# Attention turned to rows of queries, with four changes of order around it, in an eight-core HGRN2 and sliding-window trunk

## The chip, the cores and the metric

The kernel runs as one program on all 8 cores of one Trainium2 chip. No core talks to another; each makes the 128 rows of the output that are its own from its own copy of the inputs. The metric is the device time in microseconds (us) of the slowest core.

## The reference, cut to what matters

The sequence has 1024 tokens of width 1024. Layer 0 is an HGRN2 mixer (8 heads, a gated linear recurrence) and a squared-ReLU MLP; then one shared K/V is made; layer 1 is a sliding-window attention with sinks and another MLP; at the end there is an RMS norm. Each sublayer is modulated by shift, scale and gate vectors that come from `c_act @ ada_w` (14 vectors of 1024).

```python
# attention of layer 1, per chunk of 64 queries, 128 keys, 16 query heads on 4 K/V heads
s = einsum('bnqhgd,bnkhd->bhgnqk', q, k_band) * 64 ** -0.5      # masked
p = softmax(concatenate([s, sink], -1), -1)[..., :-1]
o = einsum('bhgnqk,bnkhd->bnqhgd', p, v_band).reshape(B, T, 1024)
y = o @ w_o
x = x + g1 * y
# every modulation vector: c_act @ ada_w + ada_b
# gates of the recurrence (zf) and values (zi) for all tokens:
zq, zf, zi, zg = split(h @ w_in)
```

## The kernel before, in words

**Units and splitting.** Weights come from HBM in 176 units of 128x1024 float32 (512 KB), in the order of their use (PARTS: f0, i0, f1, i1, q, g, out, w1, w2, kv, sq, so, m1, m2). SyncE sends for them (L444) in that order, as a ring slot is free: 7 slots (4 before part q, as 3 are lent), each free when the unit seven (four) before has its low part. ScalarE rounds each unit to w_hi (L543), VectorE makes w_lo = raw - w_hi (L884), and TensorE takes three products instead of one (hi*hi, lo*hi, hi*lo) for every product, at L1307. w_hi and w_lo have 5 slots (SPLIT); ScalarE may write unit v when TensorE has freed unit v - 5 (the list `released`, by the semaphore w_free or the one that ends a part). `hi_upto(u)` on ScalarE and `lo_upto(u)` on VectorE do all units up to u at the place where they stand in the engine's program. Every engine's program is an order written out by hand, and each engine does its own in order.

**Modulation tiles.** The 14 vectors are 112 tiles of 128x1024 (512 KB each). GpSimd sends for tiles 16 to 111 (L506) as slots come free, VectorE multiplies and sums one with one instruction (L891, about 1.2 us). Where VectorE does how many is a table at L53: ADA_GATES for the two gate stages, ADA_VALUES for the eight tiles of each value stage (used twice), ADA_QUERIES, ADA_W2 for the eight output tiles of w2, ADA_Q1 for the two halves of the query projection. Up to tile ADA_BEFORE - 1 there are 6 slots, 3 of them lent from the weight ring, later 3. The weight units q + 4, q + 5 and q + 6 wait on SyncE until the last modulation tile in their lent slot is done.

**First gate stage (f0).** Tokens come in 8 tiles of 128. For each of the 8 slices k of the width VectorE and ScalarE make the normed, modulated h of all tokens (L428, L580, L582), and TensorE then does the step k of all GATES_TOGETHER = 8 token tiles, in 8 PSUM banks; all 8 tiles end with k = 7. Then ScalarE takes Abs, Exp and, four tiles at a time, Ln (L598, L600, L608), VectorE makes log f (L988, L992) and the running sums (L977), TensorE the arguments of the decay (`args`), ScalarE the decayed keys (L620). VectorE's `lo_upto` of this stage stands behind the modulation tiles of the first half.

**Value stages (i0, i1).** Eight token tiles each by `token_tile`, with a state update between; VectorE does the modulation tiles of ADA_VALUES and stands before its last one in `lo_upto` for the next part's units, whose w_hi waits for the slots that the last value tile frees.

**Queries, gates, spans.** SyncE sends for the table `spans_raw` (L480, 736 KB) just ahead of unit q + 5, behind unit q + 4. ScalarE turns it to `spans` (L688) after the copies of the keys, and TensorE waits for it before part q (L1307 by way of `query_gate` and `span_sums`).

**Attention.** 16 heads in 4 groups a of 4. TensorE: scores (`att_scores`, bank<-kTa,qT), the turn of p (`att_turn`, L1580, bank<-consts,p_b), output (`att_out`, bank<-pT,va): here the stationary operand is the 64 columns of va of a head, the moving one the 128 columns of pT, and the output comes as head dimension by query. VectorE: mask and maximum (`maxima`, L1217 to L1228), sum and reciprocal (`sums`, L1234 to L1238). ScalarE: Exp (`exps`, L818), copies of the turned p (`turned`, L823, L824), w_hi-like rounding of the heads (`heads_hi`, L828); VectorE their low part (`heads_lo`, L1242). GpSimd multiplies p by the reciprocal (L522) before the turn. When all four groups are through, TensorE does the 8 units of so (`wide`), VectorE then makes y times gate and the sum (L1263, L1265).

## Time and profile before

| what | us |
|---|---|
| timed runs | 770.93 median of 3 (769.87 to 788.24) |
| the profiled execution | 778.56 |
| its span on the slowest core (core 2) | 776.7 |
| spans of all cores | 755.9 to 776.7 |
| TensorE busy | 661.1 (85%) |
| VectorE busy | 575.8 (74%) |
| ScalarE busy | 405.7 (52%) |
| GpSimd busy | 68.7 (9%) |
| HBM read | 165.35 MB, 214 GB/s over the span |

The profile names the engines PE (TensorE; PEld is its weight load), DVE (VectorE), ACT (ScalarE), POOL (GpSimd), SPq (SyncE's queue). A timeline row gives start and length in us, engine, line, instruction, out<-in and the shapes, the number of instructions merged, and in brackets how long the engine had stood idle before it and what ended that. A matmul in float32 counts as two records. A row of windows gives the stretch and its length, then busy us and number of instructions of PE, PEld, DVE, ACT and POOL, the granted TensorE clock (1.00 is the full one), the busy share of the DMA engines and GB/s. All rows are of core 2 where nothing else is said.

### The profile page before, as it was taken

The page shows a single profiled execution, that of the slowest core. Times are in us where ns is not written, and L with a number is a line of the kernel's source. Part 1 is how long each engine was busy: PE and PEld are TensorE (multiplying, and loading weights), DVE is VectorE, ACT ScalarE, POOL GpSimd, SP SyncE. Part 2 cuts the span into 40 slices and gives each one's busy share as a digit, 9 for nine tenths or more (in the row PEclk, how much of TensorE's full clock was granted, in tenths as well). Part 3 has the DMA queues.
Part 4 walks back from the last instruction along what each step waited for, and adds up shares of the span by engine and source line. Part 5 has one row for each costly group of instructions (what it writes and reads, how often), then busy time and mean ns, then how long its engine had stood idle before and what let it go on. Part 6 is the DMA issues. An engine that isn't in the chain of part 4 may idle for free.

```text
span 776.7 us, 9583 instructions; the slowest of 8 cores (755.9 to 776.7 us)
## 1 busy us (share of the span) xinstructions
PE 661.1 (85%) x3520; PEld 565.6 (73%) x3520; DVE 575.8 (74%) x914; ACT 405.7 (52%) x602; POOL 68.7 (9%) x116
## 2 busy tenths in 40 slices
PE   3179688999999959887877999999969658699995
PEld 1068556788777859886777999999958447488784
DVE  1798259767888545696668899988867565799795
ACT  4564662133561248621555666654545645688772
POOL 0000002313213200000000000011100130000000
PEclk9679899999999989997978999999988769799998
DMA  8987065979759865340125577899983593599820
GB/s 256 331 277 242 14 212 172 322 279 328 247 168 306 321 229 168 131 133 32 29 70 160 162 221 234 226 295 331 325 320 109 152 387 89 177 326 359 292 115 27
DMA packets 45486, 166.50 MB, mean 214 GB/s; under 512 B 4944, under 2 KB 5072, under 8 KB 45440
## 3 DMA queue, kind: packets, MB, share of 16 engines
q1 hardware_dynamic: 31280, 114.24, 44.7%
q0 software_dynamic: 14160, 51.65, 20.2%
q8 instruction: 28, 0.46, 0.3%
q14 instruction: 18, 0.15, 0.1%
HBM read 165.35 MB, written 0.52 MB: 214 GB/s over the span
## 4 chain that ended last, share of the span: by engine, by line
PE 49%; issue 19%; DVE 15%; DMA 10%; ACT 4%; POOL 1%; SPq 1%; ACTq 0%; DVEq 0%; POOLq 0%
PE bank L1307 48%; DMA raw<-in_weights 6%; DMA ada_raw<-in_ada 4%; DVE w_lo L884 3%; DVE e_b L1028 2%; DVE ada_raw L891 1%; DMA spans_raw<-in_spans 1%; ACT w_hi L543 1%; POOL p_b L522 1%; DVE bank L992 1%; SPq L458 1%; DVE a_own L1062 1%; DVE xn L1145 0%; DVE lf_ring L988 0%; DVE hl L1141 0%
## 5 line engine op out<-in xcount | busy, mean ns | idle before, releaser
L884 DVE TENSOR_TENSOR w_lo<-raw,w_hi 128x1024 fp32r<-128x1024 f32 x176 | 211.3, 1220 | 49.5 <-ACT w_hi L543 47.2
L1307 PE MATMUL bank<-w_hi,h 128*128 128x512 f32 x640 | 205.9, 403 | 19.9 <-DVE h L428 16.0
L543 ACT ACTIVATE w_hi<-raw 128x1024 fp32r<-128x1024 f32 x176 | 184.3, 1056 | 52.0 <-PE bank L1307 25.9
L1307 PEld LDWEIGHTS bank<-w_hi,h 128*128 128x128 f32 x640 | 121.7, 193 | 49.6 <-issue 20.5
L1307 PE MATMUL bank<-w_lo,h 128*128 128x512 f32 x320 | 127.3, 398 | 0.0
L1307 PE MATMUL bank<-hl,w_hi 128*128 128x384 f32 x288 | 89.4, 380 | 9.2 <-DVE hl L1141 9.2
L891 DVE CUSTOM_DVE_ANT_0 ada_raw<-ada_raw,cact 128x1024 f32<-128x1024 f32 x60 | 72.1, 1222 | 17.5 <-DMA ada_raw<-in_ada 16.8
L1307 PE MATMUL bank<-hl,w_lo 128*128 128x192 f32 x288 | 74.7, 259 | 0.0
L1307 PE MATMUL bank<-hid,w_hi 128*128 128x384 f32 x256 | 72.9, 359 | 0.0
L1307 PEld LDWEIGHTS bank<-w_lo,h 128*128 128x128 f32 x320 | 61.5, 192 | 13.8
L1307 PEld LDWEIGHTS bank<-hl,w_hi 128*128 128x128 f32 x288 | 56.7, 197 | 11.2 <-issue 9.8
L1307 PE MATMUL bank<-hid,w_lo 128*128 128x192 f32 x256 | 64.1, 250 | 0.0
L506 POOL DMA_DIRECT2D ada_raw<-in_ada x57 | 30.8, 540 | 349.4 <-DVE ada_sum L891 349.4
L1307 PEld LDWEIGHTS bank<-hl,w_lo 128*128 128x128 f32 x288 | 58.1, 202 | 0.0
L658 ACT ACTIVATE t_b<-bank 128x192 f32<-128x192 f32 x68 | 22.5, 331 | 62.2 <-PE bank L1307 62.2
L891 DVE CUSTOM_DVE_ANT_0 raw<-raw,cact 128x1024 f32<-128x1024 f32 x39 | 46.6, 1222 | 7.4 <-DMA raw<-in_ada 7.2
L1307 PE MATMUL bank<-h,w_hi 128*128 128x384 f32 x128 | 40.8, 382 | 11.8 <-ACT spans L688 8.9
L1307 PEld LDWEIGHTS bank<-hid,w_lo 128*128 128x128 f32 x256 | 48.9, 191 | 0.0
L1307 PEld LDWEIGHTS bank<-hid,w_hi 128*128 128x128 f32 x256 | 48.1, 188 | 0.0
L647 ACT ACTIVATE v_ring<-bank 128x512 f32<-128x512 f32 x12 | 7.2, 597 | 65.1 <-PE bank L1307 65.1
L1307 PE MATMUL bank<-w_hi,hid 128*128 128x512 f32 x128 | 39.8, 392 | 1.5 <-DVE w_lo L884 1.5
L1307 PEld LDWEIGHTS bank<-h,w_hi 128*128 128x128 f32 x128 | 25.8, 201 | 13.0 <-issue 9.1
(236 smaller groups left out, 1043.5 us busy)
## 6 DMA issues: line engine op xcount, KB each, us to landing
raw<-in_weights SPq DMA_DIRECT2D x176, 512.0 KB, 5.7
ada_raw<-in_ada POOLq DMA_DIRECT2D x57, 512.0 KB, 7.7
raw<-in_ada POOLq DMA_DIRECT2D x39, 512.0 KB, 7.2
x_all<-in_xT SPq DMA_DIRECT2D x8, 512.0 KB, 10.4
ada_h<-in_ada SPq DMA_DIRECT2D x8, 512.0 KB, 18.1
raw_h<-in_weights SPq DMA_DIRECT2D x1, 2560.0 KB, 9.6
ada_raw<-in_ada SPq DMA_DIRECT2D x3, 512.0 KB, 17.8
ada_raw<-in_weights SPq DMA_DIRECT2D x1, 1536.0 KB, 13.0
```

The source lines that it names most:

```text
L458: eng.dma_start(x_all[:, k, :], xT[k]).then_inc(x_in[k], 16)
L506: eng.dma_start(ada_place(t), ada[t]).then_inc(ada_in[ada_slot(t)], 16)
L522: eng.tensor_tensor(p_b[:, m, :], p_b[:, m, :], stat[:, 7, m].rearrange("p (s o) -> p s o", o=1) .broadcast_to([P, 4, KEYS]), ALU.mult).th ...
L543: eng.activation(w_hi[:, v % SPLIT, :], raw_place(v), ACT.Copy).then_inc(hi_done, 1)
L647: eng.activation(value_tile(n, gc), value_bank(g, n), ACT.Copy).then_inc(v_done, 1)
L658: eng.activation(t_b[:, i % 2, :], product_bank(i)[:, OWN:2 * OWN], ACT.Copy).then_inc(pa_t, 1)
L884: eng.tensor_tensor(w_lo[:, v % SPLIT, :], raw_place(v), w_hi[:, v % SPLIT, :].bitcast(f32), ALU.subtract).then_inc(lo_done, 1)
L891: eng.tensor_tensor_reduce(out=ada_place(a), in0=ada_place(a), in1=cact[:, 0, :], scale=1.0, scalar=0.0, op0=ALU.mult, op1=ALU.add, accum_ ...
L992: eng.tensor_tensor(gate_bank(g, n), gate_bank(g, n), f, ALU.subtract).then_inc(lnk_done, 1)
L1028: ins = eng.tensor_tensor(spans4[:, :, :, side, :], spans4[:, :, :, side, :], src[:, :, :, side, :], ALU.mult)
L1062: eng.copy_predicated(a_own[:, m, :], mask_own(j).rearrange("p (o n) -> p o n", o=1) .broadcast_to([P, 4, P]), heads4(bank[so % 4], P)).th ...
L1307: return eng.matmul(o, a, b, start=start, stop=stop, skip_group_check=loose)
```

## The change

Five things are changed.

1. GATES_TOGETHER is 6: six token tiles of the first gate stage step through k together, the tiles 6 and 7 follow with `token_tile`; the slots of w_hi are freed in the last of them.
2. Eight modulation tiles are done earlier: ADA_VALUES has four more (done in both value stages), ADA_W2 four fewer, ADA_Q1 none. ADA_BEFORE goes from 94 to 102, and with it what GpSimd and SyncE wait for.
3. The spans' DMA stands ahead of unit q + 4 and not behind it.
4. Attention by rows of queries: `att_out` takes pT as stationary and va as moving operand, so that the output comes as query by head dimension. VectorE multiplies it by the reciprocal (`normalised`), TensorE turns it back (`rows_turn`), and `heads_hi` and `heads_lo` read the turned half of the bank. GpSimd's four multiplications of p are gone; `att_turn` waits for the exponentials.
5. The units of so are done in pieces between the groups (`so_steps`); the orders of ScalarE and VectorE are written out anew, and the w_hi and w_lo of so 0 to 3 (and w_hi of so + 4) are made ahead of the attention.

```diff
--- before.py
+++ after.py
@@ -51,7 +51,7 @@
 ADA_GATES, ADA_VALUES, ADA_QUERIES, ADA_W2, ADA_Q1 = (
-    ((0, 3, 2), (12, 8, 3)), (1, 3, 3, 3, 4, 4, 4, 3), (0,) * KT, (3, 3, 2, 2, 2, 2, 0, 0), (2, 2))
+    ((0, 3, 2), (12, 8, 3)), (2, 4, 4, 4, 4, 4, 4, 3), (0,) * KT, (3, 3, 2, 2, 0, 0, 0, 0), (0, 0))
 ADA_BEFORE = ADA_TILES - sum(ADA_W2) - sum(ADA_Q1)
@@ -70,7 +70,7 @@
 BATCH = 4
-GATES_TOGETHER = TILES
+GATES_TOGETHER = 6
@@ -244,6 +244,7 @@
         xt = in_zone("xt", 26, [P, D])
+        o_rows = in_zone("o_rows", 14, [P, 4, 2 * P])
         o_hl1 = in_zone("o_hl1", 0, [P, KT, 2, P], f32r)
@@ -293,7 +294,8 @@
         q_ready, q_out, qt_ready, qt_done = (sem(n) for n in ("q_ready", "q_out", "qt_ready", "qt_done"))
-        as_ready, as_step, sm_step, as_exp, as_norm = (sem(n) for n in ("as_ready", "as_step", "sm_step", "as_exp", "as_norm"))
+        as_ready, as_step, sm_step, as_exp, ot_ready, on1_done = (
+            sem(n) for n in ("as_ready", "as_step", "sm_step", "as_exp", "ot_ready", "on1_done"))
         pt_ready, pt_done, pv_ready, oh_done, ol_done = (
@@ -474,7 +476,7 @@
                     eng.dma_start(stage[:, :], masks_in).then_inc(tables_in, 16)
-                if u == PARTS["q"] + SPLIT:
+                if u == PARTS["q"] + RAW_EARLY:
@@ -514,13 +516,6 @@
-            eng.wait_ge(a_zero, 2)
-            for a in range(4):
-                m = slice(4 * a, 4 * a + 4)
-                eng.wait_ge(sm_step, 3 * a + 3)
-                eng.tensor_tensor(p_b[:, m, :], p_b[:, m, :], stat[:, 7, m].rearrange("p (s o) -> p s o", o=1)
-                                  .broadcast_to([P, 4, KEYS]), ALU.mult).then_inc(as_norm, 1)
@@ -806,6 +801,8 @@
                     gate_row(0)
+                    hi_upto(PARTS["so"] + 3)
+            for gq in range(2):
                 eng.wait_ge(qt_ready, gq + 1)
@@ -824,17 +821,23 @@
             def heads_hi(a):
-                eng.wait_ge(pv_ready, a + 1)
-                eng.activation(o_hl1[:, 2 * a:2 * a + 2, 0, :], heads4(bank[6 + a % 2][:, 0:2 * P], P), ACT.Copy)\
+                eng.wait_ge(ot_ready, a + 1)
+                eng.activation(o_hl1[:, 2 * a:2 * a + 2, 0, :], heads4(bank[6 + a % 2][:, 2 * P:4 * P], P), ACT.Copy)\
                    .then_inc(oh_done, 1)
-            hi_upto(PARTS["so"] + 2)
+            hi_upto(PARTS["so"] + 4)
             exps(0)
-            for a in range(4):
-                if a < 3:
-                    exps(a + 1)
-                turned(a)
-                heads_hi(a)
+            exps(1)
+            turned(0)
+            exps(2)
+            turned(1)
+            exps(3)
+            heads_hi(0)
+            turned(2)
+            heads_hi(1)
+            turned(3)
+            heads_hi(2)
+            heads_hi(3)
             u0 = PARTS["so"]
@@ -1239,18 +1242,34 @@
                 eng.wait_ge(oh_done, a + 1)
-                eng.tensor_tensor(o_hl1[:, 2 * a:2 * a + 2, 1, :], heads4(bank[6 + a % 2][:, 0:2 * P], P),
+                eng.tensor_tensor(o_hl1[:, 2 * a:2 * a + 2, 1, :], heads4(bank[6 + a % 2][:, 2 * P:4 * P], P),
                                   o_hl1[:, 2 * a:2 * a + 2, 0, :].bitcast(f32), ALU.subtract).then_inc(ol_done, 1)
+            def normalised(a):
+                eng.wait_ge(pv_ready, a + 1)
+                eng.wait_ge(sm_step, 3 * a + 3)
+                of_tile = lambda ap: ap.rearrange("p (j h n) -> p j h n", j=2, h=2)
+                eng.tensor_tensor(of_tile(o_rows[:, a, :]), of_tile(bank[6 + a % 2][:, 0:2 * P]),
+                                  stat[:, 7, 4 * a:4 * a + 4].rearrange("p (h j o) -> p j h o", h=2, o=1)
+                                  .broadcast_to([P, 2, 2, HALO]), ALU.mult).then_inc(on1_done, 1)
+            lo_upto(PARTS["so"] + 3)
             maxima(0)
-            for a in range(4):
-                if a < 3:
-                    maxima(a + 1)
-                sums(a)
-                if a < 3:
-                    lo_upto(PARTS["so"] + a)
-            for a in range(3):
-                heads_lo(a)
+            maxima(1)
+            sums(0)
+            maxima(2)
+            sums(1)
+            maxima(3)
+            normalised(0)
+            sums(2)
+            normalised(1)
+            heads_lo(0)
+            sums(3)
+            normalised(2)
+            heads_lo(1)
+            normalised(3)
+            heads_lo(2)
             lo_upto(PARTS["so"] + SPLIT - 1)
@@ -1363,12 +1382,7 @@
                                 ins.then_inc(z_ready, 1)
-                        if k in (1, 3, 5):
-                            ins.then_inc(w_free, 1)
                     eng.wait_ge(const_in, 16)
-                    args(1)
-                    args(2)
-                    args(3)
                 for n in range(GATES_TOGETHER if g == 0 else 0, TILES):
@@ -1643,7 +1657,7 @@
             def att_turn(a):
-                eng.wait_ge(as_norm, a + 1)
+                eng.wait_ge(as_exp, a + 1)
                 if a == 0:
@@ -1658,27 +1672,37 @@
                 wait(eng, ol_done, a - 1)
-                for half in range(2):
-                    for jj in range(2):
-                        j = 2 * a + jj
-                        hd = (2 * (j // 4) + half) * HALO
-                        o = bank[6 + a % 2][HALO * half:HALO * half + HALO, jj * P:(jj + 1) * P]
+                for jj in range(2):
+                    for half in range(2):
+                        hd = (2 * ((2 * a + jj) // 4) + half) * HALO
+                        at = jj * P + half * HALO
+                        o = bank[6 + a % 2][:, at:at + HALO]
                         s = 4 * a + 2 * half + jj
-                        mm(o, va[:, 0, hd:hd + HALO], pT0[:, s, :], True, False)
-                        ins = mm(o, va[:, 1, hd:hd + HALO], pT1[:, s, :], False, True)
+                        mm(o, pT0[:, s, :], va[:, 0, hd:hd + HALO], True, False)
+                        ins = mm(o, pT1[:, s, :], va[:, 1, hd:hd + HALO], False, True)
                 ins.then_inc(pv_ready, 1)
+            def rows_turn(a):
+                eng.wait_ge(on1_done, a + 1)
+                for jj in range(2):
+                    ins = turn(bank[6 + a % 2][:, (2 + jj) * P:(3 + jj) * P], o_rows[:, a, jj * P:(jj + 1) * P])
+                ins.then_inc(ot_ready, 1)
...
                 att_scores(a)
-            for a in range(4):
-                att_turn(a)
-                if a == 0:
-                    att_scores(3)
-                att_out(a)
-            def wide(part, n, lhs, ready, between=None):
-                for b in range(n):
+            att_turn(0)
+            att_scores(3)
+            att_out(0)
+            att_turn(1)
+            att_out(1)
+            rows_turn(0)
+            att_turn(2)
+            att_out(2)
+            rows_turn(1)
+            def wide(part, n, steps, lhs, ready, between=None):
+                for b in steps:
                     u = PARTS[part] + b
@@ -1692,10 +1716,21 @@
                         ins.then_inc(w_free, 1)
-                ins.then_inc(y_ready, 1)
+                if b == n - 1:
+                    ins.then_inc(y_ready, 1)
+            def so_steps(*steps):
+                wide("so", KT, steps, lambda k: (o_hl1[:, k, 0, :], o_hl1[:, k, 1, :]),
+                     lambda k: eng.wait_ge(ol_done, k // 2 + 1))
+            att_turn(3)
             eng.wait_ge(as_step, 6 * 4)
-            wide("so", KT, lambda k: (o_hl1[:, k, 0, :], o_hl1[:, k, 1, :]), lambda k: eng.wait_ge(ol_done, k // 2 + 1))
+            so_steps(0, 1)
+            att_out(3)
+            rows_turn(2)
+            so_steps(2, 3)
+            rows_turn(3)
+            so_steps(4, 5, 6, 7)
             gate_row(1)
@@ -1719,7 +1754,7 @@
-            wide("m2", FF_TILES, lambda f: (hid1[:, f, 0, :], hid1[:, f, 1, :]),
+            wide("m2", FF_TILES, range(FF_TILES), lambda f: (hid1[:, f, 0, :], hid1[:, f, 1, :]),
                  lambda f: wait(eng, mhid, f // 4 + 1 if f % 4 == 0 else 0), lambda: hidden_turn(7))
...
 def kernel(**inputs):
```

## Rows read from the trace of the kernel before

**Rows 1.** Cores: span and mean granted TensorE clock.
```profile
core 2: 776.7 us, clock 0.920
...
core 5: 772.3 us, clock 0.929
```

**Rows 2.** Timelines of TensorE, VectorE and ScalarE, first gate stage: start us, us, instruction.
```profile
43.01 1.19 PE L1307 MATMUL bank<-w_hi,h 128*128 128x512 f32 x2 [16.05 <-DVE h L428]
...
95.86 2.05 PE L1307 MATMUL bank<-lf,consts 128*128 128x512 f32 x2 [6.40 <-ACT k L613]
...
63.81 1.23 DVE L428 TENSOR_TENSOR h<-hf_all,h 128x1024 fp32r<-128x1024 f32 x1
...
73.69 1.23 DVE L428 TENSOR_TENSOR h<-hf_all,h 128x1024 fp32r<-128x1024 f32 x1 [0.29 <-ACT h L582]
...
102.05 1.22 DVE L884 TENSOR_TENSOR w_lo<-raw,w_hi 128x1024 fp32r<-128x1024 f32 x1
...
84.74 0.60 ACT L598 ACTIVATE lf<-bank 128x512 f32<-128x512 f32 x1 [11.14 <-PE bank L1307]
...
111.58 1.06 ACT L543 ACTIVATE w_hi<-raw 128x1024 fp32r<-128x1024 f32 x1 [4.50 <-DMA raw<-in_weights]
```

**Rows 3.** Timelines at the value stages' ends (core 0's last), and one window.
```profile
164.29 1.23 DVE L884 TENSOR_TENSOR w_lo<-raw,w_hi 128x1024 fp32r<-128x1024 f32 x1 [6.51 <-ACT w_hi L543]
...
270.08 1.23 DVE L884 TENSOR_TENSOR w_lo<-raw,w_hi 128x1024 fp32r<-128x1024 f32 x1 [5.43 <-ACT w_hi L543]
...
168.27 0.58 ACT L647 ACTIVATE v<-bank 128x512 f32<-128x512 f32 x1
...
159.94 1.23 DVE L884 TENSOR_TENSOR w_lo<-raw,w_hi 128x1024 fp32r<-128x1024 f32 x1 [2.31 <-ACT w_hi L543]
...
240.00:260.00 20.00, 20.00 (x90) 15.48 (x89) 16.09 (x30) 2.57 (x4) 6.99 (x13) 1.00 1.00 312
```

**Rows 4.** Timelines of SyncE, ScalarE, TensorE at the spans, and a window.
```profile
275.59 0.43 SPq L480 DMA_DIRECT2D spans_raw<-in_spans  x1
...
282.82 1.43 ACT L688 ACTIVATE spans<-spans_raw 128x1472 fp32r<-128x1472 f32 x1 [5.52 <-DMA spans_raw<-in_spans]
...
284.51 0.66 PE L1307 MATMUL bank<-h,w_hi 128*128 128x384 f32 x1 [8.88 <-ACT spans L688]
...
284.50:288.30 3.80, 3.79 (x17) 3.80 (x17) 0.76 (x2) 0.36 (x2) 0.00 (x0) 0.60 1.04 395
```

**Rows 5.** ScalarE's timeline, last three w2 tiles.
```profile
552.77 0.33 ACT L658 ACTIVATE t_b<-bank 128x192 f32<-128x192 f32 x1 [0.19 <-PE bank L1307]
...
561.88 0.33 ACT L658 ACTIVATE t_b<-bank 128x192 f32<-128x192 f32 x1
...
573.36 0.31 ACT L658 ACTIVATE t_b<-bank 128x192 f32<-128x192 f32 x1
```

**Rows 6.** Timelines of the attention, engine by engine.
```profile
613.01 2.93 PE L1307 MATMUL bank<-kTa,qT 64*128 64x192 f32 x16 [1.28 <-ACT qT L811]
...
626.90 1.97 PE L1580 MATMUL bank<-consts,p_b 128*128 128x128 f32 x8 [5.80 <-POOL p_b L522]
...
632.79 1.09 PE L1580 MATMUL bank<-consts,p_b 128*128 128x128 f32 x8
...
647.72 1.58 PE L1307 MATMUL bank<-pT,va 128*64 128x128 f32 x16 [1.16 <-ACT pT L824]
...
649.23 0.74 PE L1307 MATMUL bank<-w_hi,o_hl 128*128 128x512 f32 x2
...
616.93 1.23 DVE L891 CUSTOM_DVE_ANT_0 ada_raw<-ada_raw,cact 128x1024 f32<-128x1024 f32 x1 [6.74 <-DMA ada_raw<-in_ada]
...
661.20 1.22 DVE L1263 TENSOR_TENSOR y<-bank,rows 128x1024 f32<-128x1024 f32 x1 [2.13 <-issue]
...
620.79 1.49 ACT L818 ACTIVATE p_b<-p_b,stat 128x192 f32<-128x192 f32 x4 [3.74 <-DVE stat L1228]
...
624.56 2.29 POOL L522 TENSOR_TENSOR p_b<-p_b,stat 128x768 f32<-128x768 f32 x1 [13.26 <-DVE stat L1238]
```

## The prediction, made before the result was known

> **What bounds the kernel now.** I read the cores first, then the chain of waits, then each engine's timeline in the five stretches that the edits touch. The profiled execution took 778.56 us, the span of its slowest core, 776.7, and 1.9 around it. Core 2 is that core; core 5, the next, ends 4.4 earlier [rows 1]. The median of the timed runs is 770.93, so core 2 carries some 4 to 8 us that a usual execution lacks; where I can tell them I name them. TensorE is busy 85% of the span and for long stretches without a gap. So an edit pays only where TensorE stands still, or works at the low one of its two clock levels (1.2 instead of 2.4 GHz, granted clock 0.5). The reader is to see these places:
> - After the first gate stage TensorE stands 6.4 us for ScalarE's keys [rows 2].
> - After the last value tile it stands 8.9 us for the spans, and starts again at the low level [rows 4].
> - In the last w2 tile it waits for weights that come late [rows 5].
> - In the attention it waits for VectorE and GpSimd [rows 6].
>
> **First gates, 6 + 2.** Today all 8 tiles take a step at each of the 8 k. TensorE starts at 43.01 and ends 6.40 before 95.86, at 89.46. With four cold steps at twice a warm one's length that makes 46.45 / (60 + 4 x 2) = 0.68 us a step. VectorE delivers the k at 42.9, 47.9, 54.0, 58.9, 65.0, 70.0, 73.4 and 74.9 (start plus length of eight rows, of which k = 4 and k = 7 are shown) [rows 2]. With 6 tiles a k costs 4.1 us warm against VectorE's 5 to 6, so TensorE now waits for VectorE: after k = 3 it would be idle from about 63.0 to 65.0, the longest gap. k = 5 ends at 74.1, after k = 6 has come, so from there TensorE is the late one: k = 7 starts at 74.1 + 4.1 = 78.2, and its first tile is ready at 78.9. ScalarE starts on that tile at 84.74 today: 5.8 earlier. Tiles 6 and 7 then take 2 x 8 x 0.68 = 10.9, from 82.3 to 93.2, and the exponentials and logarithms of the first tiles run beside them. That is where the 6.4 of idle time goes. What is late next: VectorE's w_lo of unit 4 at 102.05 sends for unit 8, which ScalarE gets at 111.58 [rows 2], and behind it stand the second logarithms. This chain hangs on VectorE and moves whole, as its three modulation tiles and sums have their inputs by then (the decay arguments of tile 2 end at 93.2 + 3 matmuls of 1.0, half of the cold 2.05 [rows 2], = 96.2, and its sum is due at 96). The slots of w_hi are freed only in the last tile, which ends at 93.2, and are wanted at 99. I take 5.7. Ends: 0, if gaps drop the clock during the stage (the two-us gap is the only one of weight), and 6.4, the whole idle time.
>
> **Eight modulation tiles moved.** Each value stage gets 4 more, each 1.2 us of VectorE and 512 KB. The work of VectorE lies in TensorE's cover. Near the end of both stages VectorE stands before w_lo for 6.51 and 5.43 us on core 2, on core 0 only 2.31 in the first [rows 3]. The transfers set the pace: at 312 GB/s [rows 3] a tile takes 1.7, so 4 tiles 6.7. Behind ScalarE's copy TensorE has some slack of its own: w_lo runs from 164.29 and the last value tile is drained at 168.27 [rows 3]; the next unit is wanted a step pair (1.4) later, so w_lo may start 4.2 later than it does. Cover is 6.5 + 4.2 against 6.7 on core 2; on core 0 6.5 against 6.7. I take 0; ends 0 and 4 (both stages late by 2). GpSimd's zeroing of the score tiles slips behind the last modulations to about 280, long before it is used. The four tiles of the query stage go: the fourth waits 6.74 us for its transfer and holds VectorE until 618.16, while the first scores are there at 613.01 + 2.93/2 = 614.5 [rows 6]. That is 3.7 on core 2 (on the others 0 to 1.1, by the same view). The w2 stage loses 4 of 14 tiles, 2.1 MB or 6.7 us of transfers in a stretch where the transfer engines are busy all the time. Its last tile takes 573.36 - 561.88 = 11.48 against 9.11 for the one before [rows 5], and the sum behind it waits another 0.9 for a late w_lo: 2.4 + 0.9 = 3.3, of which I take 3.0; ends 0 and 3.5.
>
> **Spans a unit sooner.** Today unit q + 4 waits in SyncE's queue for a modulation tile of the last value step, and the spans stand behind it: issued at 275.59, cast by ScalarE at 282.82 after 5.52 of idle time [rows 4]. Now the spans wait only for the last decayed keys, long made by then, and unit q + 4 behind them for a tile that VectorE does before the stage's last w_lo. ScalarE casts as soon as its key copies are done: 5.5 sooner. Also TensorE's idle time shrinks from 8.9 to 3.4. The granted clock over 284.50 to 288.30 is 0.60 [rows 4]; at 1.00 that work is 3.8 x 0.4 = 1.5 shorter. What is late next is VectorE: its modulations, now later by the tiles and the spans' bytes, end at about 280, where its first low part of log f is wanted at 281. I take 5.5 + 1.5 - 0.5 = 6.5; ends 3 and 7.5.
>
> **Attention.** Up to the first turn of p today: 626.90 - 618.16 = 8.7, in which two maxima, a sum and GpSimd's 2.29 lie [rows 6]. Now the turn waits for the exponentials alone: the maxima of group 0 end 2.6 after VectorE starts (618.16 to ScalarE's 620.79), the exponentials take 1.6 [rows 6]: 4.2, so 4.5 are saved. From there to the product with y: 661.20 - 626.90 = 34.3 today. New, TensorE in its order: turns 2.0 + 3 x 1.3, scores of group 3 1.65, four outputs, four pairs of row turns 0.3 each, and the eight units of so that take 661.20 - 649.23 = 12.0 [rows 6]. An output group costs 1.58 warm and today loads 64 stationary columns at a time; now it loads 128, as the turn does at 1.09 / 8 = 0.136 each [rows 6], so 16 x 0.136 = 2.2 (ends 1.6 and 3.2). The sum is 2.0 + 3.9 + 1.65 + 8.8 + 1.2 + 12.0 = 29.6. Idle between: 1 after turn 1 and 1 after turn 2, both for ScalarE's copies, and 1.8 before unit so + 5, whose w_hi stands behind the last heads' copy on ScalarE: 33.4, which saves 0.9. The new hops (a multiplication of about 0.4 and a row turn) are covered by the turns and by units 0 to 3, which TensorE does between the groups. Together 4.5 + 0.9 = 5.4, less 0.3 for hand-overs: 5.1; ends 0 and 10.
>
> In the Trainium skill, "TensorE: Matmul & The Clock Gate", section "LDWEIGHTS (loading the stationary operand)", the time of a load goes by its number of columns. By that rule the loads of an output group double, and if they are all that counts a group takes 3.2, four of them 4 us more than in my sum, and this stage saves 1. No row here shows the new shape.
>
> **Sum.** 5.7 + 0 + 3.7 + 3.0 + 6.5 + 5.1 = 24.0 against the profiled 778.56: 754.6. Of this the 3.7 and 2 of the 3.0 belong to core 2 of that execution. A usual execution saves 5.7 + 6.5 + 5.1 + some 2.5 = 19.8. From the median: 770.93 - 19.8 = 751.
>
> **Rivals.**
> 1. Half of it comes. The wins sit in front of resources that are nearly full: the value stages' transfers take back 4, gaps in the first gates keep the low clock and the gain is 2, the attention gives 1. 770.93 - 2 - 6.5 - 1 - 2.5 + 4 = 763. For it: transfers at a share of 1.00 in the value stages, core 0's 2.31 [rows 3], the attention's turns at either clock level (1.97 and 1.09) [rows 6]. Against: the cover counted above.
> 2. Slower, by the value stages. If a tile's transfer takes r and not 1.7 us, as all eight cores read more at once, the 22 tiles behind a stage's first six are late: VectorE, which comes to its w_lo at 164.29 - 6.51 = 157.8 today [rows 3], comes at 157.8 + 4r + 18 (r - 1.7) and is wanted at 168.5. It decides from r = 1.9; at 2.7 each stage loses 18 and the sum is 770.93 - 20 + 36 = 787. Against: SyncE sends almost nothing in these stretches, and 1.7 is held today with the transfers as full as they can be.
> 3. The attention gains all that its waits hold: TensorE stays at the high level through it, 10 instead of 5.1: 746.
>
> **How the numbers follow.** Forecast (747 to 755) 0.55, rival 3 0.13, rival 1 0.28, rival 2 0.04. A change under 2%, 15.4 us, is about what a measurement of this kernel can't tell from none. Faster by over 2% means under 755.5: the forecast, rival 3 and a little of rival 1, 0.70; within 2% 0.27; slower 0.03. The range holds the forecast, rival 3 down to 744 and rival 1 up to 762.
>
> **What would show it.** First gates: ScalarE's first Abs at about 79, TensorE's arguments at 93 with no wait, unit 8's w_hi at 106. Values: VectorE's wait before w_lo near 0, no gap in TensorE at the stage's end. Spans: cast right behind the key copies, TensorE's gap 3.4 at level 1.00. w2: eight tiles of 9.1. Attention: the first maxima as soon as scores are there, the first turn 4.2 later, y 33.4 after it. The forecast fails if TensorE shows waits for w_lo at the end of a value stage, or if the gates' start moves by less than 4.

## The result, and the profile after

The kernel after took 775.64 us (median of 7 runs, 773.62 to 831.11); the forecast was 751.0, range 744 to 762. The kernel before, run beside it, took 769.87 to 824.47 in seven executions (median 788.24). The ratio of 1.006, 95% interval 1.0039 to 1.008, sets the three fast executions of before (769.87 to 771.58) against three of the kernel after that pass for fast only because both halves of the chip hold slowed cores: each has four to six cores at a lowered clock, and none of the seven executions of the kernel after is without such cores. So the change made nothing faster, and the lowered clock is the reason.

The cores of the profiled execution (774.46 us):

```profile
core 0: 750.8 us, clock 0.930
core 1: 746.1 us, clock 0.949
...
core 6: 769.0 us, clock 0.912
core 7: 772.4 us, clock 0.900
```

Cores 0 and 1 end where the forecast puts the whole kernel. The other six end 18 to 26 us later, at a lower mean clock. In before the slowest core had 0.920 [rows 1]. The page of core 7 shows where, in the rows of TensorE and its granted clock over the span, 19.3 us a digit:

```profile
PE   4278989999999989986967999999988789699995
...
PEclk9579888888889999997999899999998959799998
```

TensorE's row is near full, and its clock is at 8 tenths from the fifth to the twelfth digit. The windows of core 7 (left: stretch, busy us and count of PE, PEld, DVE, ACT, POOL; then clock, DMA share, GB/s):

```profile
60.00:70.00 10.00, 7.74 (x33) 5.76 (x32) 9.86 (x17) 5.09 (x5) 0.00 (x0) 0.97 0.93 279
70.00:100.00 30.00, 30.00 (x109) 23.44 (x108) 14.08 (x21) 16.60 (x24) 3.02 (x4) 0.81 0.27 84
100.00:150.00 50.00, 47.61 (x181) 35.36 (x181) 39.75 (x65) 17.78 (x25) 11.30 (x21) 0.81 0.80 247
150.00:220.00 70.00, 70.00 (x272) 56.98 (x272) 47.73 (x79) 21.17 (x30) 16.15 (x30) 0.81 0.84 260
220.00:230.00 10.00, 10.00 (x38) 7.89 (x37) 4.90 (x4) 7.24 (x10) 0.00 (x0) 0.84 0.78 242
230.00:280.00 50.00, 50.00 (x235) 39.17 (x235) 39.63 (x69) 11.76 (x17) 13.54 (x26) 1.00 0.82 261
```

And of core 1, in the same stretches of the same execution:

```profile
70.00:100.00 30.00, 27.92 (x114) 20.81 (x112) 15.60 (x22) 20.18 (x30) 3.02 (x4) 1.00 0.32 93
100.00:150.00 50.00, 48.36 (x221) 37.43 (x222) 40.09 (x67) 14.53 (x21) 12.16 (x23) 1.00 0.83 259
150.00:220.00 70.00, 69.49 (x302) 55.15 (x301) 57.49 (x92) 33.67 (x46) 15.84 (x30) 1.00 0.90 290
...
230.00:280.00 50.00, 46.76 (x235) 39.33 (x233) 37.89 (x65) 17.38 (x28) 12.72 (x23) 0.97 0.97 306
```

This is a third level of the granted clock, 0.81 (0.8125 in the records), beside 1.00 and 0.5; before was at 1.00 in the second value stage [rows 3]. It lies over core 7 from 68 to 229 us (the expectations below say 66), from within the first gate stage to within the second value stage. In 150 to 220 TensorE, busy all the time, does 272 matmul records where core 1 does 302. In the Trainium skill, "TensorE: Matmul & The Clock Gate", Part 1, there is a peak-current limiter that takes a die to 13/16 of the full clock, 1.95 GHz, to be budgeted for sustained dense work on all cores. The level agrees; that it takes whole dies does not, as below.

Core 1 shows what the change does without it. The rows that answer to [rows 2], TensorE, ScalarE, VectorE:

```profile
41.55 1.19 PE L1326 MATMUL bank<-w_hi,h 128*128 128x512 f32 x2 [14.04 <-DVE h L430]
...
63.62 0.73 PE L1326 MATMUL bank<-w_hi,h 128*128 128x512 f32 x2 [1.70 <-DVE h L430]
...
95.27 1.02 PE L1326 MATMUL bank<-later,consts 128*128 128x512 f32 x2
```

```profile
77.75 0.60 ACT L593 ACTIVATE lf<-bank 128x512 f32<-128x512 f32 x1 [5.63 <-PE bank L1326]
...
103.72 1.06 ACT L538 ACTIVATE w_hi<-raw 128x1024 fp32r<-128x1024 f32 x1 [2.71 <-DMA raw<-in_weights]
```

First gate 36.2 after TensorE's start (41.7 before), no idle time ahead of the arguments, the longest of TensorE's pauses 1.70. At the end of the first value stage, in place of the 6.51 of idle time [rows 3]:

```profile
156.26 1.22 DVE L894 CUSTOM_DVE_ANT_0 ada_raw<-ada_raw,cact 128x1024 f32<-128x1024 f32 x1 [0.66 <-DMA ada_raw<-in_ada]
157.41 0.08 DVE L894 DVE_READ_ACCUMULATOR2_ANT ada_sum<- 128x1 f32 x1
157.41 1.22 DVE L887 TENSOR_TENSOR w_lo<-raw,w_hi 128x1024 fp32r<-128x1024 f32 x1
```

The spans and w2's last tile (ScalarE), and TensorE behind the spans, for [rows 4] and [rows 5]:

```profile
268.51 1.45 ACT L683 ACTIVATE spans<-spans_raw 128x1472 fp32r<-128x1472 f32 x1
...
545.30 0.33 ACT L653 ACTIVATE t_b<-bank 128x192 f32<-128x192 f32 x1 [1.16 <-PE bank L1326]
...
554.40 0.33 ACT L653 ACTIVATE t_b<-bank 128x192 f32<-128x192 f32 x1 [1.15 <-PE bank L1326]
```

```profile
270.21 0.41 PE L1326 MATMUL bank<-h,w_hi 128*128 128x384 f32 x1 [3.24 <-ACT spans L683]
```

The cast has no idle time ahead of it (5.52 before), TensorE stands 3.24 in place of 8.88, the tile takes 9.10 in place of 11.48 (all the numbers of before are those of its core 2). On core 7 the same cast stands at 288.87, 20.4 later. The attention, for [rows 6], on TensorE and then VectorE:

```profile
598.44 1.97 PE L1594 MATMUL bank<-consts,p_b 128*128 128x128 f32 x8 [2.06 <-ACT stat L816]
...
605.87 2.00 PE L1326 MATMUL bank<-va,pT 128*128 128x64 f32 x16 [1.16 <-ACT pT L821]
...
625.85 0.72 PE L1326 MATMUL bank<-w_hi,o_hl 128*128 128x512 f32 x2 [1.80 <-DVE w_lo L887]
```

```profile
594.29 1.02 DVE L1220 SCALAR_TENSOR_TENSOR p_b<-bank,consts 128x384 f32<-128x384 f32 x2 [1.74 <-PE bank L1326]
...
630.40 1.23 DVE L1282 TENSOR_TENSOR y<-bank,rows 128x1024 f32<-128x1024 f32 x1 [1.21 <-issue]
```

The first turn comes 4.15 after the maxima begin, y 32.0 after the turn. Core 7 has the same order at another clock; its first output group and a window:

```profile
621.05 3.67 PE L1326 MATMUL bank<-va,pT 128*128 128x64 f32 x16
...
614.00:639.00 25.00, 20.07 (x96) 17.68 (x96) 14.99 (x39) 10.64 (x29) 0.00 (x0) 0.56 0.90 291
```

And before, in one execution, core 0 from its first turn on, then a window of core 2:

```profile
612.42 1.97 PE L1580 MATMUL bank<-consts,p_b 128*128 128x128 f32 x8 [5.86 <-POOL p_b L522]
...
643.25 1.23 DVE L1263 TENSOR_TENSOR y<-bank,rows 128x1024 f32<-128x1024 f32 x1 [2.13 <-issue]
...
612.00:632.00 20.00, 13.90 (x107) 11.34 (x108) 10.80 (x24) 8.88 (x23) 6.54 (x4) 0.88 0.84 286
```

```profile
627.00:649.00 22.00, 16.52 (x103) 13.82 (x104) 10.28 (x24) 8.16 (x21) 6.18 (x3) 0.72 0.62 241
```

### The profile page after: what moved, and what is told of

The parts are those of the page before. It is cut to its first block, busy times and chain, and to the rows that moved or that the text cites. A ratio compares the mean times of both kernels' runs of the same rounds, so it can differ in the third digit from the quotient of the medians.

```text
span 772.4 us, 9602 instructions; the slowest of 8 cores (746.1 to 772.4 us)
## 1 busy us (share of the span) xinstructions
PE 679.3 (88%) x3528; PEld 580.1 (75%) x3528; DVE 577.2 (75%) x918; ACT 404.3 (52%) x602; POOL 60.2 (8%) x112
## 4 chain that ended last, share of the span: by engine, by line
PE 48%; issue 31%; DVE 12%; DMA 3%; ACT 3%; SPq 1%; POOL 1%; POOLq 0%; DVEq 0%; ACTq 0%
PE bank L1326 48%; DMA raw<-in_weights 2%; DVE w_lo L887 2%; DVE e_b L1031 2%; DVE ada_raw L894 1%; DMA ada_raw<-in_ada 1%; DVE x_all L948 1%; DVE h L430 1%; SPq L460 1%; DVE ada_h L894 1%; ACT w_hi L538 1%; DVE a_own L1065 1%; DVE ada_z L894 0%; DVE a_halo L1071 0%; DVE s_o L1053 0%
## 5 line engine op out<-in xcount | busy, mean ns | idle before, releaser
L1326 PE MATMUL bank<-w_hi,h 128*128 128x512 f32 x640 | 218.6, 425 | 21.5 <-DVE h L430 17.7
L538 ACT ACTIVATE w_hi<-raw 128x1024 fp32r<-128x1024 f32 x176 | 183.9, 1056 | 48.3 <-PE bank L1326 33.4
L1326 PEld LDWEIGHTS bank<-w_hi,h 128*128 128x128 f32 x640 | 130.5, 208 | 54.2 <-issue 19.9
L1326 PE MATMUL bank<-w_lo,h 128*128 128x512 f32 x320 | 134.0, 419 | 0.0
L894 DVE CUSTOM_DVE_ANT_0 ada_raw<-ada_raw,cact 128x1024 f32<-128x1024 f32 x57 | 68.7, 1222 | 15.9 <-DMA ada_raw<-in_ada 15.6
L1326 PEld LDWEIGHTS bank<-w_lo,h 128*128 128x128 f32 x320 | 66.3, 207 | 14.5
L894 DVE CUSTOM_DVE_ANT_0 raw<-raw,cact 128x1024 f32<-128x1024 f32 x42 | 50.6, 1222 | 6.5 <-DMA raw<-in_ada 6.3
L508 POOL DMA_DIRECT2D ada_raw<-in_ada x54 | 29.2, 540 | 295.2 <-DVE ada_sum L894 295.2
L1326 PE MATMUL bank<-h,w_hi 128*128 128x384 f32 x128 | 39.4, 373 | 6.2 <-ACT spans L683 3.2
L1326 PE MATMUL bank<-w_hi,hid 128*128 128x512 f32 x128 | 39.9, 393 | 1.9 <-DVE w_lo L887 1.9
L1326 PE MATMUL bank<-h,w_lo 128*128 128x192 f32 x128 | 32.7, 256 | 0.0
```

The source lines that it names most:

```text
L508: eng.dma_start(ada_place(t), ada[t]).then_inc(ada_in[ada_slot(t)], 16)
L538: eng.activation(w_hi[:, v % SPLIT, :], raw_place(v), ACT.Copy).then_inc(hi_done, 1)
L894: eng.tensor_tensor_reduce(out=ada_place(a), in0=ada_place(a), in1=cact[:, 0, :], scale=1.0, scalar=0.0, op0=ALU.mult, op1=ALU.add, accum_ ...
L1326: return eng.matmul(o, a, b, start=start, stop=stop, skip_group_check=loose)
```

## The experiments

**Four kernels on a second chip.** The question was what brings the level: the pauses of TensorE in 6 + 2 and the common restart (theory A), denser work as such (A'), the moved tiles (B), or chance (C). An execution is called free below when none of its cores has a mean granted clock under 0.918: in the profiles no core without the 0.81 level is under 0.920, and none with it is over 0.912. The kernel before was free here in five executions of eight; the kernel after did not run on this chip.

*Eight together* is the kernel after with all eight first gate tiles in one:

```diff
-GATES_TOGETHER = 6
+GATES_TOGETHER = TILES
```

(with w_free at k = 1, 3, 5 and the arguments behind the loop, as before).

> The changed kernel with its first gate stage as before: all 8 tiles step through k together; the other four changes stay. Theory A (the pauses of TensorE in the 6 + 2 stage, after which all cores start again at once, bring the granted clock of 0.81 that cores 2 to 7 show from 66 to 226 us): no core shows 0.81, spans of all cores 750 to 757, time 753 to 758, ratio about 0.98. Theory B (the eight moved modulation tiles and their transfers bring it): 0.81 stays, time 775 to 782. Theory C (it comes by chance, whatever the kernel): some executions of this and of the kernel before show it too, about as often as those of the changed kernel.

Measured: 759.79, 785.02, 761.29, 761.0; ratio 0.9891 (0.9863 to 0.992). *6 + 2 alone* is the kernel before with the gate loop of the kernel after:

> The kernel before with the 6 + 2 gate stage alone. Theory A: 0.81 from about 66 to 226 on several cores, which lose 20 to 25 us; the time is 785 to 792, ratio about 1.02. Cores without it gain 5: 765. Theories B and C: no more 0.81 than in the kernel before, time 765, ratio 0.993.

Measured: 764.31, 764.32, 765.68, 763.42; ratio 0.9934 (0.9912 to 0.9956), no 0.81 in the profile. Its pauses are those of the kernel after (the longest 1.72 on core 1), and theory A missed. As the kernel after was not tried on this chip, that shows only that the pauses do not bring the level on every chip. *No pause* has eight tiles for k 0 to 2 and six from there (tiles 6 and 7 then do k = 3 to 7), so TensorE has a single gap up to 85, of 0.37 on core 1:

```diff
-                        for n in range(GATES_TOGETHER):
+                        for n in range(TILES if k < GATES_ALL else GATES_TOGETHER):
...
```

> The changed kernel, but all 8 tiles step together for k = 0 to 2 and six from k = 3; tiles 6 and 7 then do k = 3 to 7. TensorE then has work at every moment up to the last tile (8 steps of 0.68 take 5.5 us against VectorE's 5 to 6, and it is 3 us behind VectorE at k = 3), and the first tile is ready at about 79 as in the changed kernel. Theory A: no 0.81, all cores 746 to 752, time 750 to 755, ratio 0.975. Theory A', that it is not the pause but the denser work as such, gives 0.81 here too and 774. Theory B: 774.

Measured: 758.15, 774.62, 834.08, 778.03; one of the four is free. Slowed cores come without the pauses, as they do in the kernel before. *Tiles back* is the kernel after with the modulation tiles where they were:

```diff
-    ((0, 3, 2), (12, 8, 3)), (2, 4, 4, 4, 4, 4, 4, 3), (0,) * KT, (3, 3, 2, 2, 0, 0, 0, 0), (0, 0))
+    ((0, 3, 2), (12, 8, 3)), (1, 3, 3, 3, 4, 4, 4, 3), (0,) * KT, (3, 3, 2, 2, 2, 2, 0, 0), (2, 2))
```

> The changed kernel with the eight modulation tiles back at their old places (w2 stage and query projection). Theory A: 0.81 stays from 66 to 226 on several cores; time 776 to 781 (774 and what the moved tiles save, 2 to 6). Theory B: 0.81 is gone, time 753 to 757.

Measured: 783.61, 780.47, 782.95, 763.82, 764.15, 779.94, 783.94. Two of the seven are free. In the profiled one the level lies over another stage, w1 and w2. Windows of core 5, then of core 1, same execution:

```profile
430.00:550.00 120.00, 120.00 (x727) 120.00 (x727) 95.14 (x158) 63.25 (x108) 5.30 (x10) 0.81 0.75 241
```

```profile
430.00:550.00 120.00, 120.00 (x843) 120.00 (x842) 106.08 (x169) 70.35 (x113) 7.41 (x14) 1.00 0.86 279
```

Theory B missed too: slowed cores come without the moved tiles. But none of the four counts (three of four free, four of four, one of four, two of seven) is told from the five of eight of the kernel before, and the profile of tiles back has no 0.81 in the value stages, so these runs leave open what brings the level from 68 us on.

**Four on a third chip.** The kernel after again, unchanged, and three parts of it.

> The kernel after, unchanged, on another day and beside others. Theory C (chance, the 0.81 level comes to any kernel with the same odds, and 0 of 7 was luck): about half of its executions come out at 748 to 752, the rest at 767 and more. Theory D (the kernel: its TensorE work is dense enough and its cores start it near enough together that the level comes nearly always): 767 to 785 in nearly all executions, cores that are not slowed at 746 to 752.

Measured: 773.4 to 782.2 in ten executions, median 775.12, ratio 1.0085 (1.0052 to 1.0119), and none of them is free, while the kernel before was at 766.66 to 781.0 in 26, of which 25 are free. Cores of the profiled one:

```profile
core 1: 747.9 us, clock 0.947
core 2: 767.9 us, clock 0.910
core 3: 771.3 us, clock 0.901
core 4: 744.6 us, clock 0.951
```

One pair, cores 2 and 3, is under 0.81; its neighbours 0 and 1 on the same die are not. Chance as the only cause falls. *6 + 2 and tiles*, the kernel before with these two:

> The kernel before with the first gate tiles 6 + 2 and the eight modulation tiles moved, spans and attention as before. Theory D, in the form that the value stages alone decide (all that runs between 40 and 226 us is the same as in the kernel after): the 0.81 level from about 66 us in most executions, 778 to 790, the cores without it at 759 to 762. Theory C: 760 to 763 in about half of them.

Measured: 774.59, 771.69, 774.86, 784.33, 777.13, 787.96; none is free, and in the profiled one cores 6 and 7 are at 0.81 from 67 us. So spans and attention are not needed for it. *Attention alone*:

> The kernel before with the new attention alone (queries in rows, division behind the values' product, output projection begun between the groups). Both theories: undisturbed executions 763 to 766 (5 to 7 us under the kernel before, from the 6.9 us that core 1 of the kernel after gained between first maxima and y), ratio 0.991 to 0.994; theory D: as often slowed as the kernel before, about one in two.

Measured: median 774.16, ratio 1.0044 (1.0015 to 1.0073): slower, and both theories had it 5 to 7 faster. VectorE of core 3, ahead of the first maxima:

```profile
609.75 1.23 DVE L894 CUSTOM_DVE_ANT_0 ada_raw<-ada_raw,cact 128x1024 f32<-128x1024 f32 x1 [3.31 <-DMA ada_raw<-in_ada]
...
611.11 4.62 DVE L887 TENSOR_TENSOR w_lo<-raw,w_hi 128x1024 fp32r<-128x1024 f32 x4
615.65 0.55 DVE L1220 SCALAR_TENSOR_TENSOR p_b<-bank,consts 128x384 f32<-128x384 f32 x1
```

The four low parts that the new order puts ahead of the maxima stand behind a modulation tile that waits for its transfer, and the first maxima come 4.6 late. With the tile gone from there they are done before the scores come. *Tiles alone*:

> The kernel before with the eight modulation tiles moved alone. Both theories: the w2 stage 2.4 shorter and the query stage 1 or less, undisturbed executions 766 to 768, ratio 0.994 to 0.998; the value stages unchanged. Theory D: if the moved tiles make the value stages the place of the 0.81 level by themselves, most executions are slowed from there (785 and more); else as often as before.

Measured: median 763.94, ratio 0.9928 (0.9896 to 0.9959), more than the 766 to 768 that the two stages had been taken to give. SyncE and ScalarE of core 3 show the rest of it:

```profile
266.24 0.43 SPq L480 DMA_DIRECT2D spans_raw<-in_spans  x1
```

```profile
274.44 1.43 ACT L688 ACTIVATE spans<-spans_raw 128x1472 fp32r<-128x1472 f32 x1 [0.42 <-DMA spans_raw<-in_spans]
```

The cast waits 0.42 here, where it waited 3.4 on the same core of before, though the line that sends for the spans stands where it stood. Over the eight cores it waits 0 to 2.1, against 3.1 to 6.9; the spans are sent for 180.0 us after the third gate tile is read, against 187.1 (medians).

**Four on a fourth chip.** Two repeats, and two new kernels. *Filled* forms the products of tiles 6 and 7 beside the six and throws them away, so TensorE has no pause:

```diff
-                        for n in range(GATES_TOGETHER):
+                        for n in range(TILES):
...
-                            if k == KT - 1:
+                            if k == KT - 1 and n < GATES_TOGETHER:
```

> 6 + 2 alone, as in the earlier run, for a count. Theory S (the 0.81 level follows on TensorE's pulsed load in the first gate stage, where six tiles leave TensorE pauses of 1.2 to 1.7 us in each turn of VectorE's, from 52 to 70 us): the stage is the same as in the kernel after, so the level from about 66 us comes here too in part of the executions, 775 to 785. Theory M (6 + 2 and the moved tiles bring it only together, since 6 + 2 alone had it in 0 of 4 and both together in 6 of 6): 763 to 766 in all executions.

> The kernel after with the eight first gate tiles together again, as in the earlier run, for a count and an interval. Theories S and M: no level from 66 us, 758 to 762 in at least eight executions of ten, ratio 0.986 to 0.992 to the kernel before. Theory L (the level comes because the kernel is denser as a whole): slowed in most.

> The kernel after, but the products of tiles 6 and 7 are formed beside the six as well, and thrown away (the two are computed again behind them as in the kernel after): TensorE is full from 45 to 98 us without a pause. First Abs at 85, everything behind it as in the kernel after; cores that are not slowed at 752 to 758, the sum 5.7 longer than the kernel after's 746 to 752. Theory S: no pauses, so no 0.81 level from 66 us, 755 to 762 in most executions. Theory L (it is the unbroken load of TensorE from 45 to 98 us, which 8 together ends with a pause at 85): the level in all executions as in the kernel after or more, 775 to 785.

*7 + 1* has GATES_TOGETHER = 7:

> The kernel after with the first gate tiles 7 + 1. TensorE's pauses shrink from 1.2 to 1.7 us a turn to 0.5 or less; first Abs at 81 to 83. Theory S: the level comes seldomer than in the kernel after (0 undisturbed executions of 17), and undisturbed executions are at 752 to 757. Theory L: slowed as often as the kernel after, since tile 7 again follows without a pause, 772 to 782.

Measured medians: 797.75, 808.5, 813.68 and 791.86, but the kernel before was at 818.96 here, with one of eleven executions free. In the profiled executions the level begins near 50 us (on one pair of cores at 123; not in that of eight together), from 391 to 417, or from 658 to 687, in one, two or all three of these stages. The time forecasts of all four missed, none of the four kernels had a free execution, and the runs tell nothing of the kernel's part. The same four kernels, with the kernel after in place of 7 + 1, came to a fifth chip that was harder still:

> 6 + 2 alone. Theory K (the level is a property of chip and kernel together; on a chip that spares the kernel before, only the kernels with both 6 + 2 and the moved tiles have it nearly always): 762 to 766 wherever the kernel before is at 767 to 773. Theory S (the pauses of TensorE in 6 + 2 bring it, with or without the moved tiles): 775 and more in most executions, where the kernel before is spared.

> The kernel after with the eight first gate tiles together. Theories K and S: 757 to 762 in most executions, where the kernel before is spared; ratio 0.986 to 0.992.

> The kernel after with the products of tiles 6 and 7 formed beside the six and thrown away, so that TensorE has no pause from 45 to 98 us. Theory S: spared like the kernel with eight together, 755 to 764. Theory L (TensorE's unbroken load before and behind 66 us): slowed like the kernel after, 776 to 785.

> The kernel after, beside the three others on the same chip. Theories K, S and L: slowed from the value stages in nearly all executions, 773 to 785, as in the 17 before; if the kernel before is spared here and this one too, all three fall and the level is a matter of the chip alone.

Medians 814.75, 812.24, 816.01 and 807.87 against 818.79. The kernel after is 11 us ahead there in the median (797.8 to 815.35 against 788.27 to 847.98), with no free execution on either side. Its level begins at 50 and not at 68, as in the three others. Core 1 and core 7 of one execution of it, and the windows of core 7:

```profile
core 1: 749.5 us, clock 0.944
...
core 7: 805.8 us, clock 0.841
```

```profile
110.00:200.00 90.00, 90.00 (x359) 72.43 (x359) 63.75 (x107) 19.91 (x29) 23.16 (x43) 0.81 0.84 272
440.00:550.00 110.00, 110.00 (x667) 110.00 (x667) 88.24 (x153) 59.74 (x109) 3.19 (x6) 0.81 0.69 221
700.00:780.00 80.00, 78.68 (x316) 65.34 (x315) 65.96 (x63) 56.80 (x63) 0.00 (x0) 0.81 0.79 255
```

**Two on a sixth chip.**

> 6 + 2 alone. On a chip that spares the kernel before (most of its executions undisturbed): theory K 762 to 766 in most executions; theory S 775 and more in most. On a chip where the kernel before is slowed in most of its executions, both are slowed and the run tells nothing of the two.

> The kernel after with the products of tiles 6 and 7 formed twice, so that TensorE has no pause from 45 to 98 us. On a chip that spares the kernel before: theory S 755 to 764 in most executions, theory L 776 to 785 in most. On a chip where the kernel before is slowed in most of its executions, all are slowed and the run tells nothing.

Medians 794.33 and 782.31 against 786.88; the kernel before was free in 2 of 11, 6 + 2 in 1 of 10, filled in none of 8. This is the second case of both expectations, and the runs tell nothing of the theories.

**All runs together.** Cores whose mean granted clock is under 0.918, as a share of all cores, in each chip's runs:

| chip | before | others |
|---|---|---|
| 1st | 3 of 7 executions at 770 to 772, cores not on record | after 0.61 |
| 2nd | 0.16 | 6 + 2 0.00, eight together 0.06, no pause 0.25, tiles back 0.25 |
| 3rd | 0.01 | after 0.62, 6 + 2 and tiles 0.79, tiles 0.07, attention 0.09 |
| 4th | 0.64 | 6 + 2 0.64, eight together 0.84, filled 0.68, 7 + 1 0.88 |
| 5th | 0.93 | 6 + 2 0.88, eight together 0.94, filled 0.96, after 0.90 |
| 6th | 0.30 | 6 + 2 0.42, filled 0.41 |

On the third chip the three kernels that ran without 6 + 2 were free in seven executions of ten or more; the two with 6 + 2 and the moved tiles were free in none of 16. 6 + 2 alone did not run there.

And the stages, in one profiled execution of each kernel, as the median over those of its cores that never had the level; that of the kernel after is the third chip's (us: from the span's start until ScalarE reads the third gate tile, from there to the spans' cast, to the first norm's root, to the second's over w1 and w2, to the first maxima, to y):

| kernel | gate | cast | root | w1, w2 | maxima | y |
|---|---|---|---|---|---|---|
| before | 85.7 | 193.5 | 134.4 | 157.0 | 37.5 | 39.8 |
| 6 + 2 alone | 79.6 | 193.5 | 134.4 | 156.9 | 37.6 | 39.9 |
| tiles alone | 84.8 | 188.8 | 134.2 | 156.4 | 37.0 | 39.9 |
| attention alone | 85.2 | 193.2 | 133.2 | 156.5 | 42.1 | 41.2 |
| tiles back | 79.6 | 187.6 | 133.6 | 157.0 | 42.3 | 37.1 |
| 6 + 2 and tiles | 80.2 | 188.1 | 133.6 | 156.3 | 37.0 | 39.9 |
| eight together | 85.2 | 187.7 | 133.4 | 156.4 | 36.8 | 36.2 |
| after | 79.8 | 187.8 | 133.5 | 156.2 | 36.8 | 39.4 |

## Why the prediction was wrong

**The step that failed** is TensorE's clock in dense work, which the sum put at no cost and without a reason: all of it was made at a granted clock of 1.00 wherever TensorE is busy, since the profiled execution of before had 1.00 and 0.5 alone. The rivals had transfers, waits, and a low clock after gaps, and none had TensorE's clock in dense work. The kernel after loses some 20 us or more to the 0.81 level on two cores or more in each of its 27 executions, and the slowest core sets the time: 745 to 760 on the cores without it, 766 and up on nearly all others. That is shown by the windows and by the casts (268.51 and 288.87). The times of before held a sign of it: 788.24 in one of three runs is 17 more than the next, and a forecast for a chip with such runs needed a case for it.

**What brings the level** was narrowed, not settled. Shown: it comes to every kernel, the one before too, at a rate that differs by chip (cores hit: 0.01 to 0.93 for the same kernel). Shown on the third chip: 6 + 2 with the moved tiles is enough for every execution, the tiles alone are not (0.07), the attention alone is not (0.09). On the second, 6 + 2 alone had none in four executions. Open: whether 6 + 2 alone would bring it on the third chip, since its three repeats came to chips that hit all kernels. It is the nearest rival to a joint effect, as up to 68 us, where the level begins in these kernels, the kernel with both edits does the same work as 6 + 2 alone. TensorE's longest pause (1.72 on core 7) ends there at 64.28; whether it has a part in this is not shown, and on the later chips the level begins near 50 in eight together too, which has no such pauses.

**The terms of the sum**, on cores free of it:
- First gates 5.7: right within the spread of the cores, 5 to 6 (85.2 to 85.7 becomes 79.6 to 80.2). The 6.4 of idle time is gone, and the pauses did not drop these cores' clock (1.00 in 70 to 100 on core 1).
- Moved tiles at 0 in the value stages, and spans 6.5: the sum of the two was right, 5.7 of 193.5 and 0.9 of the next stage. Their division was wrong. The tiles alone give 4.7 of it, the spans with the tiles back 5.9, both together 5.7: the cast's wait goes with either edit (0.42 in tiles alone). The prediction gave the moved tiles no part in the wait for the spans; why the tiles alone bring the spans sooner, by the tile that the unit ahead of them in SyncE's queue waits for, is argued from the code and was not tried.
- w2 3.0 and query stage 3.7, "some 2.5" for a usual execution: 0.8 and 0.7. The terms were read off core 2, which is the slowest of before in both stages (159.8 over w1 and w2 and 41.3 to the maxima, where the medians are 157.0 and 37.5).
- Attention 5.1: 3.6 with eight together by the medians (39.8 to 36.2), but the step had the wrong base. Its 34.3 from the first turn to y was core 2's, whose TensorE had a mean clock of 0.72 there, and the new order was added up at full clock. Core 0 of the same execution took 30.8 (612.42 to 643.25), at 0.88 over the turns and outputs. The kernel after takes 32.0 (33.4 forecast). So behind the turn it saves nothing against core 0, and the gain of 3.3 there is the 4.5 ahead of the turn (8.6 to 4.15), less 1.1. On four of eight cores of the kernel after on the third chip it saves nothing: they have the 0.5 level over the turns and the output groups, as core 7 above (0.56 from 614 to 639, a group 3.67, y 42.8 after the maxima). Three cores of before are at 42.9 to 43.0 too.
- An output group costs 2.00 at full clock, not 1.58, and the step had it at 2.2. The rule of the Trainium skill that was cited would have made it 3.2. The loads themselves grew less than it says, from 137 ns for 64 columns (core 0 of before) to 192 for 128 (core 1 of after), where twice as long would be 274.
- The hoisted low parts of so were priced at nothing and that holds only with the moved tiles. Alone they cost 4.6, so the attention part loses: 1.0044. The prediction said nothing of it.

Together the cores without the level gain 14 us by the median (762.7 to 748.9 on the third chip), not 19.8. The slowest such core there was 754.4, so an execution without the level would, by estimate, have taken some 756 (about 2 us lie around a core's span): inside the range, 5 over the forecast. No execution showed it.

**The likeliest better kernel** that was run is eight together: 0.9891 of before, 0.9863 to 0.992, on the one chip where it was told apart. It keeps everything but 6 + 2. On the fifth chip it was slower than the kernel after (812.24 and 807.87), so this is no ranking for every chip.

## What to carry to other kernels

A kernel that keeps TensorE busy on all eight cores can run at a granted clock that the profile of one free execution does not show. Look at every run's clock by core, not the profiled one's, ask what share of cores is under the top level, and give this a case with its price (here some 20 us for each stretch in the value stages or in w1 and w2). Take the base of a term from a usual core at the clock that the new order is added up at, not from the slowest one. Two edits that remove the same wait are worth the wait once; and an edit that is free only because another one clears its place must be tried alone before its price is believed.

## What the runs showed of the hardware

- A granted clock of 0.8125 that lasts: 159.7 us on core 2 (from 68.4), 160.5 on core 7 of the kernel after, 159 to 164 in all stretches that begin before 430 us, with short times at 0.5 between. Those that begin from 658 us on last to near the end of the kernel (95 to 130). It ends in the middle of unchanged work: core 7 is busy at 0.84 in 220 to 230 and at 1.00 in 230 to 280.
- It comes to both cores of a pair (0 and 1, 2 and 3, 4 and 5, 6 and 7), with starts within 0.3 us of each other, each counted from its core's first instruction, and not always to a die: cores 2 and 3 alone in the third chip's execution above. Among all executions one pair was split by the bound of 0.918.
- It costs less than its clock: TensorE does 562 matmul records for 637 from 70 to 220 us (core 7 and core 1, 0.88) and 727 for 843, 0.86, in w1 and w2, against 0.81; and 160 us of it make the cast on core 7 20.4 us late.
- Chips differ more than kernels do: the kernel before was free in 25 of 26 executions on one and in none of 11 on another (766.66 to 781.0 against 788.27 to 847.98).
